# RWKV scan of a two-block network: chained 64 x 64 steps over four quarters of the matmul array, state and output products over 128 stacked rows

## What was changed

The eight chained steps use a new helper, `quarters`: of the two blocks f of each pair, f = 0 stays on its row half, and the result of f = 1 is written to the other half, so that the 12 products of a step spread over all four quarters. A result with f = 1 thus changes sides at each step, and the operands must follow: ScalarE writes copies of M2 and F2 with the sides exchanged (M2X, F2X) and of the eye term (`crossed_eye`), VectorE one of DG. The final state product ST and the output product Y sum two products each; values and corrections are now stacked in 128 partitions (VB, KB, RB), and `stacked` forms each sum in one product over 128 rows, in place of two accumulated ones over 64. For that the evictions of VT, KHT and KBT are made by `rows_out`, two copies of 64 partitions in place of one of 128, the masked ARK and ARB by `masked_rows`, also two of 64, and UU is copied half by ScalarE and half by VectorE. The copy F moves from ScalarE to VectorE. Three groups of bonus operations (PT1) on VectorE move from the middle of a latent chunk to the place behind Z3, GpSimd copies the values ahead of the inverse keys, and some buffers change places.

```diff
+            def stacked(t, s, left, right):
+                for q in range(TQ * t, TQ * (t + 1)):
+                    o = slice((q % TQ) * HD, (q % TQ + 1) * HD)
+                    for d in range(2):
+                        for f in range(2):
+                            c = slice(q * P + f * HD, q * P + (f + 1) * HD)
+                            last = mm(bank(t, s, d)[half(f), o], left[d][:, c], right[d][:, c], start=True, stop=True)
+                return last
+            def quarters(t, left, right):
+                for q in range(TQ * t, TQ * (t + 1)):
+                    o = slice((q % TQ) * HD, (q % TQ + 1) * HD)
+                    for f in range(2):
+                        for r in range(2):
+                            last = mm(bank(t, 0, f)[half(r if f == 0 else 1 - r), o], left(r, f, q), right(r, f, q),
+                                      start=True, stop=True)
+                return last
...
# TensorE: the chained steps
-                    one_bank(t, 0, 0, ND, MD).then_inc(s_pp[t], 1)
+                    quarters(t, of(ND), of(MD)).then_inc(s_pp[t], 1)
...
-                    one_bank(t, 0, 1, M2, IND).then_inc(s_pp[t], 1)
+                    quarters(t, of(M2), crossed(IND)).then_inc(s_pp[t], 1)
...
                     pe.wait_ge(s_vd[t], e_dve.after(n, "R1"))
-                    one_bank(t, 0, 0, M2, DD).then_inc(s_pp[t], 1)
+                    pe.wait_ge(s_va[t], e_act.after(n, "M2X"))
+                    quarters(t, with_second(M2, M2X), of(DD)).then_inc(s_pp[t], 1)
...
-                    pe.wait_ge(s_va[t], e_act.after(n, "F"))
-                    one_bank(t, 0, 0, FT_, FF_).then_inc(s_pp[t], 1)
+                    pe.wait_ge(s_vd[t], e_dve.after(n, "F"))
+                    pe.wait_ge(s_va[t], e_act.after(n, "DG"))
+                    quarters(t, of(FT_), of(FF_)).then_inc(s_pp[t], 1)
...
                     pe.wait_ge(s_vd[t], e_dve.after(n, "Z1"))
-                    one_bank(t, 0, 0, F2, ZZ).then_inc(s_pp[t], 1)
+                    pe.wait_ge(s_va[t], e_act.after(n, "F2X"))
+                    quarters(t, with_second(F2, F2X), of(ZZ)).then_inc(s_pp[t], 1)
...
                     pe.wait_ge(s_va[t], e_act.after(n, "UU1"))
+                    pe.wait_ge(s_vd[t], e_dve.after(n, "UU"))
...
-                    products(t, 1, (KHT, VT1, True), (BHT, UU1, True)).then_inc(s_pp[t], 1)
+                    stacked(t, 1, KB, VB).then_inc(s_pp[t], 1)
                     if lat:
-                        products(t, 0, (VT1, ARK, True), (UU1, ARB[n % 2], True))\
-                            .then_inc(s_pp[t], 1)
+                        stacked(t, 0, VB, RB[n % 2]).then_inc(s_pp[t], 1)
# ScalarE
+                for t in range(NT):
+                    act.wait_ge(s_va[t], e_act.after(n, "M2"))
+                    for r in range(2):
+                        ins = A(M2X[half(1 - r), qs(t)], cols4(M2)[half(r), qs(t), 1], ACT.Copy)
+                    ins.then_inc(s_va[t], 1)
...
-                    flat_out(VT1, t, 1, 0).then_inc(s_va[t], 1)
+                    rows_out(VB[0], t, 0, 0)
+                    rows_out(VB[1], t, 1, 0).then_inc(s_va[t], 1)
                     act.wait_ge(s_pp[t], e_pe.after(n, "KHT"))
-                    flat_out(KHT, t, 1, 1).then_inc(s_va[t], 1)
+                    rows_out(KB[0], t, 0, 1)
+                    rows_out(KB[1], t, 1, 1).then_inc(s_va[t], 1)
...
-                    flat_out(BHT, t, 1, 1, -1.0).then_inc(s_va[t], 1)
+                    rows_out(KB[1], t, 0, 1, -1.0)
+                    rows_out(KB[0], t, 1, 1, -1.0).then_inc(s_va[t], 1)
...
-                for t in range(NT):
-                    act.wait_ge(s_pp[t], e_pe.after(n, "F"))
-                    out(FF_, t, 1).then_inc(s_va[t], 1)
# VectorE
                     if lat:
-                        masked(ARK, t, 1, "incl", 1)
+                        for d in range(2):
+                            masked_rows(RB[n % 2][d], d, t, d, "incl")
...
+                for t in range(NT):
+                    dve.wait_ge(s_pp[t], e_pe.after(n, "F"))
+                    V.tensor_copy(cols4(FF_)[:, qs(t)], outs(t, 1)).then_inc(s_vd[t], 1)
+                for t in range(NT):
+                    dve.wait_ge(s_va[t], e_act.after(n, "DG"))
+                    for r in range(2):
+                        ins = V.tensor_copy(DG[half(1 - r), qs(t), 2], DG[half(r), qs(t), 1])
+                    ins.then_inc(s_vd[t], 1)
-                if more:
-                    for t in range(NT):
+                for t in range(NT):
+                    if more:
                         first_b(t, n + 1)
-                for t in range(NT):
                     dve.wait_ge(s_pp[t], e_pe.after(n, "Z1"))
...
+                if lat and n - n0 < 3:
+                    two = slice(2 * (n - n0), 2 * (n - n0) + 2)
+                    link(V.tensor_tensor(PT1[:, two], KD[0][:, two], KD[1][:, two], ALU.add))
...
+                for t in range(NT):
+                    dve.wait_ge(s_pp[t], e_pe.after(n, "UU"))
+                    V.tensor_copy(cols4(VB[0])[half(1), qs(t)], outs(t, 0)[half(1)]).then_inc(s_vd[t], 1)
```

More of the change, by code:

```diff
@@ L479, in build @@
         KH, BH, VC = unit(4), unit(5), unit(6)
-        MD, ND, IND, M2, DD, FT_, FF_ = [unit(7 + i) for i in range(7)]
+        MD, ND = unit(7), unit(8)
+        M2, DD, FT_, FF_ = [unit(10 + i) for i in range(4)]
+        IND = CBF[:, UNIT:UNIT + 3 * RT * HD].rearrange("p (q f e) -> p q f e", q=RT, f=3)
         MOGG = unit(14, 2).rearrange("p (q f x e) -> p q f x e", q=RT, f=2, x=2)
[L482 to L485, removed]
+        F2 = unit(16)
+        VB, KB = [unit(20), unit(21)], [unit(22), unit(23)]
+        MST = unit(24)
+        RB = [[unit(19), unit(9)], [SIL[:, :, :].rearrange("p a b -> p (a b)")[:, 0:UNIT], region(15412, [UNIT])]]
+        DG = AWF[:, 3 * UNIT:3 * UNIT + 3 * RT * HD].rearrange("p (q f e) -> p q f e", q=RT, f=3)
+        F2X = AWF[:, 5 * UNIT - RT * HD:5 * UNIT].rearrange("p (q e) -> p q e", q=RT)
+        M2X = DG[:, :, 2]
+        NATURAL, CROSSED = slice(0, 2), slice(0, 3, 2)
+        FI, GS_, AK, ZZ = M2, FT_, FF_, DD
         def kr4(n):
@@ L529, in build @@
         e_dve = Events([DVE_LAT if lat else DVE_EV for lat in is_lat])
-        e_act = Events([["M2", "VT1", "KHT", "GS", "BHT", "FT", "DG", "F", "F2", "UU1"]] * NCH)
+        e_act = Events([["IX", "M2", "M2X", "VT1", "KHT", "GS", "BHT", "FT", "DG", "F2", "F2X", "UU1"]] * NCH)
         e_first = Events([["B0", "A0"]] * NCH)
@@ L533, in build @@
         e_exp = Events([["E12", "E3"]] * NCH)
-        e_pool = Events([["KR", "BH", "KH", "VC", "IND"]] * NCH)
+        e_pool = Events([["KR", "BH", "KH", "VC", "IND"] if n % CH == 0 else ["KR", "VC", "BH", "KH", "IND"] for n in range(NCH)])
         s_mix = sem("mixer_weights_loaded")
@@ L686, in products @@
                                 y = right(g, f, q) if callable(right) else right[half(g), c]
-                                to = bank(t, s, g)[half(f), o] if turn else bank(t, s, f)[half(g), o]
+                                to = bank(t, s, g)[half(1 - f if turn < 0 else f), o] if turn else bank(t, s, f)[half(g), o]
                                 last = mm(to, x, y, start=(k == 0), stop=(k == len(pairs) - 1))
@@ L700, in one_bank, with values_of, of, with_second @@
                 return last
+            def stacked(t, s, left, right):
[6 more added lines that the diff above has]
+                return last
+            def values_of(h, f, q):
+                return VB[h][half(h), q * P + f * HD:q * P + (f + 1) * HD]
+            def quarters(t, left, right):
[6 more added lines that the diff above has]
+                return last
+            def of(buf):
+                return lambda r, f, q: buf[half(r), q * P + f * HD:q * P + (f + 1) * HD]
+            def with_second(buf, second):
+                return lambda r, f, q: second[half(r), q] if f else buf[half(r), q * P:q * P + HD]
+            def crossed(buf):
+                return lambda r, f, q: buf[half(r), q, 2 * f]
             def two_rights(t, s, left, right):
@@ L737, in first_b @@
                         for g in range(2):
[L738 removed]
+                            c = q * P + (1 - d) * HD
                             o = (q % TQ) * HD
@@ L785, in rwkv_scan_pe @@
                     pe.wait_ge(s_vd[t], e_dve.after(n, "R2"))
-                    one_bank(t, 0, 1, M2, DD).then_inc(s_pp[t], 1)
+                    quarters(t, of(M2), of(DD)).then_inc(s_pp[t], 1)
                     pe.wait_ge(s_va[t], e_act.after(n, "GS"))
-                    one_bank(t, 1, 0, AK, VT1).then_inc(s_pp[t], 1)
+                    one_bank(t, 1, 0, AK, values_of).then_inc(s_pp[t], 1)
                     turned(t, 1, 1, BH).then_inc(s_pp[t], 1)
@@ L806, in rwkv_scan_pe @@
                     pe.wait_ge(s_va[t], e_act.after(n, "F2"))
-                    one_bank(t, 0, 1, F2, DG).then_inc(s_pp[t], 1)
+                    pe.wait_ge(s_vd[t], e_dve.after(n, "DGX"))
```

(61 more changed lines are left out.)

34 lines of the change are left out of this document (18 added, 16 removed).

## The program it belongs to

```python
def wkv_scan(S0, r, w, k, v, kk, bb, reverse):
    def step(S, inp):
        rt, wt, kt, vt, kkt, bt = inp
        sk = jnp.einsum('bhij,bhj->bhi', S, kkt)
        S = S * wt[:, :, None, :] - sk[..., None] * bt[:, :, None, :] + vt[..., None] * kt[:, :, None, :]
        return S, jnp.einsum('bhij,bhj->bhi', S, rt)
    S, ys = lax.scan(step, S0, xs, reverse=reverse)
    return S, jnp.moveaxis(ys, 0, 1)
```

## Where the time went without the edit

| what | value |
|---|---|
| time, median of 3 | 2918.96 us (2918.16 to 2921.04) |
| the profiled execution | 2917.2 us, span 2915.4 us |
| granted TensorE clock, whole span | 0.991 |
| TensorE / VectorE / ScalarE / GpSimd busy over the span | 96% / 70% / 21% / 10% |
| stretch 530 to 640 us (context chunks): TensorE / VectorE / ScalarE / GpSimd busy | 99.44 / 55.96 / 43.14 / 40.91 us of 110 |
| stretch 738 to 872 us (latent chunks): TensorE / VectorE / ScalarE / GpSimd busy | 118.42 / 78.41 / 47.11 / 50.27 us of 134 |

### One profiled run, no edit

The page is one execution under the profiler, slowest core; times in us unless marked ns, Lnnn a source line. Parts: engine busy times, 40 slices in busy tenths (PEclk is TensorE's granted clock), DMA queues, the critical chain, the costliest instruction groups (busy, mean ns, idle before and its releaser), DMA issues.

```text
span 2915.4 us, 59958 instructions
## 1 busy us (share of the span) xinstructions
PE 2805.7 (96%) x26036; PEld 2595.8 (89%) x26036; DVE 2039.7 (70%) x3598; ACT 610.2 (21%) x1359; POOL 291.7 (10%) x502
## 2 busy tenths in 40 slices
PE   7999998999989999999999999999999999999998
PEld 4888886887878999998899999978899999968998
DVE  6777635545655898896689889726479889854764
ACT  2000004433333002002320020024231031032201
POOL 0011002413520010010001100000000100000000
PEclk9999999999999999999999999999999999999999
DMA  7557313012006786785268868533467867722452
GB/s 297 175 182 240 126 47 112 3 59 89 18 15 205 236 296 214 252 294 190 81 216 280 276 215 276 189 117 102 146 227 257 295 202 260 262 73 90 160 181 95
DMA packets 387493, 514.19 MB, mean 176 GB/s; under 512 B 14032, under 2 KB 344976, under 8 KB 386208
## 3 DMA queue, kind: packets, MB, share of 16 engines
q1 hardware_dynamic: 347632, 366.56, 38.7%
q0 software_dynamic: 39456, 143.67, 13.9%
q10 hardware_dynamic: 144, 0.13, 0.0%
HBM read 509.28 MB, written 1.05 MB: 175 GB/s over the span
## 4 chain that ended last, share of the span: by engine, by line
PE 88%; DVE 5%; ACT 3%; DMA 2%; issue 1%; SPq 0%; DVEq 0%; ACTq 0%
PE PS L2754 40%; PE PS L2814 21%; PE PS L668 6%; PE PS L865 4%; PE PS L699 4%; PE PS L1848 2%; PE PS L1759 1%; PE PS L2826 1%; PE PS L688 1%; PE PS L1562 1%; PE PS L1468 1%; PE PS L750 1%; PE PS L2692 1%; PE PS L2667 1%; DMA W<-in_e_w_in 1%
## 5 line engine op out<-in xcount | busy, mean ns | idle before, releaser
L2754 PE MATMUL PS<-X,W 128*128 128x128 f32 x3360 | 410.2, 275 | 3.4 <-ACT JUNK L2941 3.4
L2754 PEld LDWEIGHTS PS<-X,W 128*128 128x128 f32 x3360 | 391.9, 192 | 4.7 <-ACT JUNK L2941 4.7
L2814 PE MATMUL PS<-ARENA,W 128*128 128x128 f32 (+1 forms) x2816 | 362.1, 288 | 2.0 <-DVE ARENA L3134 1.6
L2814 PEld LDWEIGHTS PS<-ARENA,W 128*128 128x128 f32 x2816 | 346.4, 192 | 11.8 <-DVE ARENA L3134 2.0
L3058 DVE SCALAR_TENSOR_TENSOR ADAW<-ADAW,CB 128x1024 f32<-128x1024 f32 x280 | 332.6, 1220 | 0.6
L2639 POOL DMA_DIRECT2D ADAW<-in_ada_rows x272 | 144.4, 532 | 1800.5 <-DVE ADAW L3058 1466.4
L2754 PE MATMUL PS<-Y,W 128*128 128x128 f32 (+2 forms) x2096 | 310.0, 301 | 2.8 <-DVE Y L3367 1.8
L2754 PEld LDWEIGHTS PS<-Y,W 128*128 128x128 f32 x2096 | 283.9, 191 | 18.1 <-issue 1.8
L2754 PE MATMUL PS<-Y,ARENA 128*128 128x128 f32 (+2 forms) x1632 | 216.1, 286 | 0.0
L2754 PEld LDWEIGHTS PS<-Y,ARENA 128*128 128x128 f32 x1632 | 202.8, 191 | 4.5
L3105 DVE TENSOR_TENSOR ARENA<-W 128x1024 f32<-128x1024 f32 (+1 forms) x120 | 159.3, 1328 | 13.1 <-DMA W<-in_ffn_in 3.3
(11 more groups left out here) (505 smaller groups left out, 4233.6 us busy)
## 6 DMA issues: line engine op xcount, KB each, us to landing
ADAW<-in_ada_rows POOLq DMA_DIRECT2D x272, 512.0 KB, 5.0
W<-in_ffn_w_gu SPq DMA_DIRECT2D x88, 1024.0 KB, 7.6
W<-in_ffn_in SPq DMA_DIRECT2D x88, 1024.0 KB, 7.0
W<-in_ffn_w_down SPq DMA_DIRECT2D x32, 1408.0 KB, 9.2
W<-in_ffn_out SPq DMA_DIRECT2D x32, 1408.0 KB, 9.3
W<-in_even_w_in SPq DMA_DIRECT2D x40, 512.0 KB, 4.7
W<-in_e_w_in SPq DMA_DIRECT2D x16, 512.0 KB, 4.5
W<-in_e_w_in SPq DMA_DIRECT2D x8, 1024.0 KB, 7.4
```

The source lines that it names most:

```text
L2754: last = mm(block_bank(b, q, half), w[left][:, k, q * P:(q + 1) * P], yb[right][:, k], start=(k == 0 and p not in (2, 5)), stop=(k == 3), ...
L2814: last = mm(block_bank(b, 0, half), w[left][:, k], hb[right][:, k], start=(k == 0 and p not in (2, 5)), stop=(k == PAIRS - 1), skip_group_ ...
```

## Measured

The edit cost 0.98% of the run time.

The changed kernel took 2951.12 us (median; 2945.38 to 2952.64), against 2922.0 us for the kernel before in the same measurement: a ratio of 1.0098, 95% interval 1.0088 to 1.0108, so about 29 us slower.

A forecast was written before the change was run, and what follows sets the result against it. TensorE was taken to set the pace in context chunks, with VectorE pacing Z1 to Z3 after the change. Four context chunks saving about 3 us each, latent chunks 0 to 1, made about 12 us less: 2907 us, 2890 to 2922 in 8 of 10.

The forecast's parts named there:

- A half's step falls from 0.70 to about 0.40 us: Chained steps on TensorE: products over four quarters in place of two shorten each half's step from 0.70 to about 0.40 us.
- half of the 38 us or less shows: Eight steps, two halves, eight chunks: 38 us saved if TensorE alone counted; most of it was expected not to arrive.
- Twelve evictions in place of six and four exchanged copies of M2 add 3.6 us to ScalarE ahead of F: ScalarE ahead of F: M2 copies at 0.36 us each and doubled VT, KHT, KBT evictions add about 3.6 us.
- a context chunk still saves 3 us: Context chunk: about 1.5 us from F2 not waiting for ScalarE's F, about 1.5 us in the steps; four chunks, 12 us.
- VectorE had 4.20 us idle behind F to take F and DG: VectorE in a context chunk: its 4.20 us of idle time was counted as room for F and DG.
- The bonus operations leave one wait of the latent chunk and enter another: Latent chunk: bonus leaves the path to F (2.8 us), returns behind Z3 ahead of UU's copy; 0 to 1 us saved.
- The slower side: ScalarE's evictions and VectorE's split masks pace every chunk, moved bonus delays ST 2 us a latent chunk; about 2927 us; slower 0.20.

## Looking back

### Why the prediction was wrong

The change makes the chained products shorter and buys that with copies. Both parts were measured: with the products alone, in the kernel before and without the copies, the time fell from 2924.3 to 2899.4 us, a ratio of 0.992; with the copies it is 2951.1 us, 1.0098 times that of before. So the main cause of the 29 us is the copies and the new order on ScalarE and VectorE, with the waits and the lower clock that come with them: they cost 52 us (1.0098 less 0.992, of 2922) and use up the 23 us more than twice. Taken out one kind at a time from the changed kernel, the exchanged copies were worth 21 us (2929.5 us without them, 1.0026 times before) and the half evictions of VT, KHT and KBT 19 us (2932.0 us with whole ones, 1.0032 times before); with the bonus operations put back the kernel took 11 us less, of which the trace shows 3 in the latent scan. The two scans (the four context chunks and the four latent chunks) differ in this. Against the kernel with the products alone the context scan of the change is 15.1 us longer, and without the exchanged copies or with whole evictions it became 9.0 or 9.8 us shorter. The latent scan is 31.5 us longer, and the same two gave back only 4.4 and 1.6 us there. So what most of the loss in the latent scan is made of stays open; taking out several kinds together wasn't tried.

- *A half's step falls from 0.70 to about 0.40 us, and half of the 38 us or less shows.* Right. In the trace of the change 24 instructions over four quarters take 0.35 to 0.61 us of the chain at full clock where two quarters take 0.70 to 0.84 in the kernel before, and the products alone gave 23 us.

- *Twelve evictions in place of six and four exchanged copies of M2 add 3.6 us to ScalarE ahead of F, and a context chunk still saves 3 us.* This is the step that failed: a context chunk became 1.7 us longer (106.6 to 113.3 us for four). The work was compared with ScalarE's idle time, 0.8 us at a time, and not put on the chain: from 566.57 to 571.30 us the chain of a context chunk was ScalarE alone, where it had been TensorE's without a gap. It was also larger. The half copies were counted at the pace of whole ones, and they don't keep it: a copy of 64 partitions that follows one on the other half starts only when that one has ended. Eight evictions took 3.99 us (0.50 each; whole ones followed each other at 0.38), and the four copies of M2 1.49 us; with KBT the rows add up to 4.7 us more than before, and the prediction's own rows (4 x 0.36 and 6 x 0.44 us) to 4.1, not 3.6. With whole evictions the context scan took 103.5 us in place of 113.3, and a part of that gain is the clock, 1.00 in place of 0.91.

- *VectorE had 4.20 us idle behind F to take F and DG.* Wrong, and the second step that failed: that idle time was a wait on the chain, and what is put into it delays what it waits for. In the change the copy F takes 1.02 us there. The exchange of DG took 2.31 us in a context chunk and 2.67 in a latent one, ahead of the first mask (on the next chunk's first product), and the prediction gave it no price at all. Its rows also show what makes it so long: 0.28 to 0.29 us a copy while GpSimd is idle, mostly 0.52 to 0.65 while it works, and in the kernel with whole evictions one that lasted 3.65 us and ended 0.14 us behind GpSimd's last instruction. The Trainium skill has this in "SBUF — State Buffer", under "Who interferes with whom": a VectorE copy within SBUF can take the port pair that VectorE shares with GpSimd, and then one of the two is blocked until the other has finished. The rows agree that the copy waits for GpSimd: beside it, each copy ended 0.14 to 0.15 us behind the end of a GpSimd instruction. That the 3.65 us row outlasted five GpSimd instructions, and not one, the runs don't explain.

- *The bonus operations leave one wait of the latent chunk and enter another; with two more masked products and shorter ST and Y, 0 to 1 us saved.* The sum was wrong: a latent chunk became 3.6 us longer (132.8 to 147.1 us for four). For the bonus itself the trace bears the step out: behind Z3 it lets ST start 2.6 us after UU is ready (823.39 for 820.82 us), and put back it stood on the chain in the middle of the chunk for 2.4 us; the latent scan was then 3.0 us shorter. That the kernel took 2937.5 us so (1.006 times the kernel before in place of 1.0098) isn't explained by this. What the sum left out of a latent chunk is the exchange of DG, at no price, and the split evictions; from 810.83 to 820.15 us its chain was VectorE alone, with the exchanged copies, the masks and the additions.

- *The slower side.* The case that the prediction set against itself named split copies that pace every chunk and the bonus that holds up ST, at 2927 us. The pacing by split copies was right, but the case was thought unlikely, held 8 us where 29 were measured, and left out the exchanged copies, which alone were worth 21.

- *The clock was not in the prediction.* Its mean fell from 1.00 to 0.91 in the context scan and from 0.97 to 0.93 in the latent one; from these means, some 20 us of each scan were at 0.50 in the change, as an estimate, and some 8 us of the latent scan before. ST and Y of a latent chunk took 5.40 us for 96 instructions, 56 ns each. At the 0.12 us for four that the products-alone kernel shows (29 ns), that would be 2.8 us, so some 2.6 us in each of three chunks that show it, about 8 us as an estimate, of which the kernel before also lost a part. The context scan, run with the same instructions in three kernels, took 113.3, 111.0 and 110.4 us at mean clocks of 0.91, 0.94 and 0.97. Two kernels with repeated products held the clock up and were not clearly faster, one of them 23 us slower; but there TensorE sat idle for 9 and 33 us of the scans without a wait that the profile shows, where the change has 1.5, so they don't measure the clock. Its share stays open: several microseconds, by the estimates here up to some 11 of the 29. The short products alone don't bring it down: their kernel had a mean clock of 1.00 in both scans, with TensorE idle for 19 of 99 and 21 of 117 us, the changed one 0.91 and 0.93, idle for 26 of 114 and 43 of 149. Nor does it follow the idle time alone: with whole evictions TensorE was idle for less of the latent scan (35 us for 42) and the clock was lower, 0.85.

The split masks of a latent chunk (two of 64 partitions and a whole one follow each other in 1.61 us where two whole ones take 0.93, so some 2.7 us for the four groups of a chunk, as an estimate), and F on VectorE, are in the remainder; they weren't taken apart.

### What to carry to other kernels

A rearrangement that saves array time is paid by the engines that have to lay the operands out. Price each new copy by its whole duration unless a row shows two of just that kind overlapping, and put it onto the chain at the place where its reader waits, not into the idle time of its engine: idle time next to a tight chain is the chain waiting for someone else. Filling idle time with work "that nobody waits for" needs the same care: with the repeated products the clock stayed up and the kernel was still not clearly faster.

### What the runs showed of the hardware

- Copies of 64 partitions that change sides do not overlap. On ScalarE eight evictions of 64 x 384 took 3.99 us, while the two of UU, both on the same half, took 0.92 and whole ones 0.87 a pair. On VectorE masks that change halves follow each other at 0.56 us, those over 128 partitions at 0.47, and the two copies of UU, both on one half, took 1.03 us together:

```profile
751.00 0.56 DVE L1162 TENSOR_TENSOR W<-PS,CT 64x384 f32<-64x384 f32 x1
751.58 0.56 DVE L1159 TENSOR_TENSOR W<-PS,CT 128x384 f32<-128x384 f32 x1
752.17 0.55 DVE L1162 TENSOR_TENSOR ADAW<-PS,CT 64x384 f32<-64x384 f32 x1
752.73 0.56 DVE L1162 TENSOR_TENSOR W<-PS,CT 64x384 f32<-64x384 f32 x1
```

  The Trainium skill, "VectorE: DVE Perf Modes", section "Two Vector instructions with no wait between them", says that a VectorE instruction whose operands start in another group of 32 partitions than the last one's is held until all earlier ones have finished. These rows agree; for ScalarE only the rows here speak.

- A VectorE copy of 64 x 192 within SBUF took 0.28 to 0.29 us while GpSimd was idle, 0.33 to 0.96 beside GpSimd in the changed kernel, and 3.50 to 3.65 us in three latent chunks of the kernel with whole evictions. Beside GpSimd it ended 0.14 to 0.15 us behind the end of one of GpSimd's instructions.

- TensorE's idle time without a wait that the profile shows was 7.3 us in the two scans of the kernel before, 11.5 with the products alone, 1.5 in the change and 33.1 with products repeated in both scans. What held it no run shows.

- A float32 product of 64 x 64 costs 29 ns an instruction over two quarters and 15 to 16 over four (0.35 us for 22 to 24), and one of 128 rows by 64 columns over both column halves 29 ns, at full clock.
